# Sums of squares for five norms: from GpSimd additions to TensorE matmuls

### What does this kernel compute?

```python
def rmsnorm(h, g):
    hf = h.astype(jnp.float32)
    hf = hf * lax.rsqrt(jnp.mean(hf * hf, axis=-1, keepdims=True) + NORM_EPS)
    return (hf * g.astype(jnp.float32)).astype(h.dtype)
...
        x = x + g1x * fourier_mix(hx, ...)          # i == 0, the same for ctx
...
        x = x + g1x * rwkv_output(...)              # i == 1
        hx = rmsnorm(x, norm_g[i, 1]) * (1.0 + sc2x) + sh2x
        x = x + g2x * ec_moe(hx, ...)
...
    for l in range(DEPTH):                          # the second block
        x = x + mixed @ w_out[l]
        h2 = rms_norm(x, norm2[l])
        x = x + jnp.square(jax.nn.relu(h2 @ w_up[l])) @ w_down[l]
    return rms_norm(x, final_norm)
```

### Which lines change?

The additions on GpSimd and their semaphore are taken out. TensorE takes a matmul with ones for the squares of every one of the 8 tiles, accumulating in one bank: tile k-1 after the matmuls of tile k in the Fourier and the dense projections, tiles 2j-2 and 2j-1 in the middle of block j of the last four feed-forward blocks, the rest behind them. The dense projections rotate over 8 banks in place of 7, and their sums go to bank 0 in place of bank 7.

```diff
--- before.py
+++ after.py
@@ -424,7 +424,6 @@
         ex_filled, ex_drained, ex_drained_act = (sem(n) for n in ("ex_filled", "ex_drained", "ex_drained_act"))
 
         norm_dve, norm_act, norm_pe, norm_pool = (sem(n) for n in ("norm_dve", "norm_act", "norm_pe", "norm_pool"))
-        squares_added = sem("squares_added")
 
         late_summed, late_copied, late_turned, late_placed, late_ready = (sem(n) for n in ("late_summed", "late_copied", "late_turned", "late_placed", "late_ready"))
         mix_filled, mix_drained = sem("mix_filled"), sem("mix_drained")
@@ -903,21 +902,6 @@
                 if k == KT - 1:
                     m.then_inc(norm_pe, me.add("np"))
 
-            def added_squares(n, parts):
-
-                pe.wait_ge(squares_added, n)
-                for sq, b, cols in parts:
-                    mm(b[:, 0:cols], ones, sq[:, 0, 0:cols], 0, 2)
-
-            def last_squares(tiles, parts):
-
-                for k in tiles:
-                    pe.wait_ge(norm_act, me.t["na"].at(k + 1))
-                    for sq, b, cols in parts:
-                        m = pe.matmul(b[:, 0:cols], ones, sq[:, k, 0:cols], start=False, stop=(k == KT - 1))
-                m.then_inc(norm_pe, me.add("np"))
-                me.t["na"].n += KT
-
             def scaled(k):
 
                 pe.wait_ge(norm_dve, me.t["nd"].at(k + 1 - KT))
@@ -936,7 +920,7 @@
                     m = pe.transpose(b[0:in_.shape[1], at:at + rows], in_, ident[0:rows, 0:rows])
                 m.then_inc(filled, me.add("filled"))
 
-            def dense(segs, first=None, again=None):
+            def dense(segs, first=None, then=None):
 
                 pe.wait_ge(slab_loaded[me.slot()], me.landed())
                 w = me.next_slab()
@@ -944,21 +928,27 @@
                     for h, n in segs:
                         if me.reuses():
 
-                            pe.wait_ge(*(again or (drained, me.reused())))
+                            pe.wait_ge(drained, me.reused())
                         b = me.next_bank()
                         for k in range(KT):
                             if first and j == 0:
                                 first(k)
                             m = mm(b[:, 0:n], w[:, k, j * 128:(j + 1) * 128], h[:, k, :], k, KT)
                         m.then_inc(filled, me.add("filled"))
+                    if then:
+                        then(j)
+
                 pe.drain().then_inc(slab_used, 1)
 
-            def dense_summed(segs, parts, n):
+            def dense_summed(segs, parts):
+
+                def lagged(j):
+                    if 4 * half + j:
+                        square_sum(4 * half + j - 1, parts)
 
                 for half in range(2):
-                    dense(segs, again=(norm_dve, me.t["nd"].at(1)))
-                added_squares(n, parts)
-                last_squares([KT - 1], parts)
+                    dense(segs, then=lagged)
+                square_sum(KT - 1, parts)
 
 
             pe.wait_ge(tables_loaded, 64)
@@ -1091,8 +1081,9 @@
                     if part == 0:
                         m = mm(b[:, 0:n], w128[0:4, 128 * f:128 * f + 128], FM[0:4, :], 4, 5)
                     m.then_inc(filled, me.add("filled"))
-            added_squares(1, [(sqx, P[6], NX), (sqc, P[7], NC)])
-            last_squares([KT - 1], [(sqx, P[6], NX), (sqc, P[7], NC)])
+                if f:
+                    square_sum(f - 1, [(sqx, P[6], NX), (sqc, P[7], NC)])
+            square_sum(KT - 1, [(sqx, P[6], NX), (sqc, P[7], NC)])
             me.width = 8
 
             def moe(l, ctx):
@@ -1600,9 +1591,7 @@
             gate_product(KT)
             pe.wait_ge(*rk_done("dve", KT, "res"))
             me.first_bank()
-            me.width = 7
-            dense_summed([(Rx[:, 1:KT + 1, :], NX)], [(sqx3, P[7], NX)], 2)
-            me.width = 8
+            dense_summed([(Rx[:, 1:KT + 1, :], NX)], [(sqx3, P[0], NX)])
             moe(1, False)
             for b in (P[0], P[7]):
                 for k in range(KT):
@@ -1829,14 +1818,12 @@
 
                 pe.wait_ge(*at_done("act", l, "ot", len(ATTENTION) - 1))
                 me.first_bank()
-                me.width = 7
-                dense_summed([(OT, NX)], [(sq2, P[7], NX)], l * 2 + 3)
-                me.width = 8
+                dense_summed([(OT, NX)], [(sq2, P[0], NX)])
                 me.t["na"].n += 1
                 me.t["nd"].n += 2 * KT
                 pe.wait_ge(drained, me.first_bank())
 
-                def block_of(n, a, sums, b, ready=None, turned=None, made=None, last=True):
+                def block_of(n, a, sums, b, ready=None, turned=None, made=None, between=None, last=True):
 
                     def term(name, left, right, each=None):
 
@@ -1865,6 +1852,8 @@
                     term("p7", sums[2], b["t3"])
                     summed(2)
                     term("p5", sums[0], b["t1"])
+                    if between:
+                        between()
                     summed(3)
                     term("p6", sums[1], b["t2"])
                     if turned:
@@ -1893,9 +1882,15 @@
                         def rows_ready(second):
                             return lambda k: pe.wait_ge(ff_made, l * 48 + (24 * c + 3 * k + 1 + second))
 
-                        block_of(12 * c + 8 + j, down_weights(w), sum_down, rows_b, ready=rows_ready if j == 0 else None, made=l * 48 + (24 * c + 24) if j == 0 else None)
-                added_squares(l * 2 + 4, [(hx, P[7], NX)])
-                last_squares([KT - 2, KT - 1], [(hx, P[7], NX)])
+                        def tiles_summed():
+
+                            for k in (2 * j - 2, 2 * j - 1):
+                                square_sum(k, [(hx, P[7], NX)])
+
+                        block_of(12 * c + 8 + j, down_weights(w), sum_down, rows_b, ready=rows_ready if j == 0 else None, made=l * 48 + (24 * c + 24) if j == 0 else None,
+                                 between=tiles_summed if c and j else None)
+                for k in (KT - 2, KT - 1):
+                    square_sum(k, [(hx, P[7], NX)])
                 me.t["nd"].n += KT
 
 
@@ -2189,7 +2184,7 @@
             variance_roots(KT)
             affine(KT)
             tile_squares([(resx, sqx3)])
-            root(rstd, [(P[7], NX)])
+            root(rstd, [(P[0], NX)])
             act.wait_ge(late_ready, 2)
             shifts([(hx, 0)], 1, 1)
             moe(1, False)
@@ -2314,7 +2309,7 @@
                 rows_back(len(ATTENTION) - 1)
                 assert ak.rest() == 0
                 tile_squares([(resx, sq2)])
-                root(rstd2, [(P[7], NX)])
+                root(rstd2, [(P[0], NX)])
                 me.t["nd"].n += KT
                 for n in range(FF):
                     if n > FF - 4:
@@ -3125,18 +3116,6 @@
                 w = me.next_slab()
                 pool.tensor_tensor(wsum[0][:, 4 * half:4 * half + 4, :], w[:, 0:4, :], w[:, 4:8, :], ALU.add)
                 pool.tensor_tensor(wsum[1][:, 4 * half:4 * half + 4, :], w[:, 0:4, :], w[:, 4:8, :], ALU.subtract).then_inc(norm_pool, 1)
-            def squares_summed(tiles, parts):
-
-                for k in tiles:
-                    if k > 1:
-                        pool.drain()
-                    pool.wait_ge(norm_act, me.t["na"].at(k + 1))
-                    for sq in parts:
-                        m = pool.tensor_tensor(sq[:, 0, :], sq[:, 0, :], sq[:, k, :], ALU.add)
-                return m
-
-            me.t["na"].n = 1 + 2 * KT
-            squares_summed(range(1, KT - 1), [sqx, sqc]).then_inc(squares_added, 1)
             pool.wait_ge(rows_stored, 96)
             with pool.Fori(0, NE // 2) as i:
                 pool.wait_ge(index_ready, i + 1)
@@ -3198,16 +3177,9 @@
                     masked_scores(p, 1 - d, 2)
                 assert rk.rest() == 0
 
-            me.t["na"].n = 3 * (1 + 2 * KT)
-            squares_summed(range(1, KT - 1), [sqx3]).then_inc(squares_added, 1)
-
             me.t["slab"].n = SLABS - 2 * LAYER_SLABS - NE * EXPERT_SLABS // 2
-            me.t["na"].n += 2 * (1 + 2 * KT)
             with me.loop("layer", 2) as l:
                 me.t["slab"].n += 8
-                me.t["na"].n += 1
-                squares_summed(range(1, KT - 1), [sq2]).then_inc(squares_added, 1)
-                me.t["na"].n += KT + 1
 
                 def sums(a, s1, s2, s3, s4):
 
@@ -3235,10 +3207,6 @@
                         w = me.next_slab()
                         pool.wait_ge(ff_pe, l * FF + n)
                         sums(down_weights(w), *sum_down)
-                        if c and j:
-                            m = squares_summed([k for k in (2 * j - 2, 2 * j - 1) if k], [hx])
-                m.then_inc(squares_added, 1)
-                me.t["na"].n += KT
 
         if K.wrong:
             raise ValueError(f"counts of the loops: {sorted(K.wrong)}")
```

### What did one profiled run look like?

How to read it: one execution, slowest core, us unless ns; L and a number is a source line. 1 busy time by engine, 2 the same in 40 slices (tenths; PEclk the granted TensorE clock), 3 DMA queues, 4 the chain that set the end, 5 groups by cost and what they waited for, 6 DMA issues and landing times.

```text
span 4419.8 us, 93452 instructions
## 1 busy us (share of the span) xinstructions
PE 4002.8 (91%) x39960; PEld 2608.9 (59%) x39960; DVE 1730.6 (39%) x3445; ACT 871.4 (20%) x1893; POOL 707.4 (16%) x643
## 2 busy tenths in 40 slices
PE   5889999989888888888879999999999989999998
PEld 4534444455477777777534443447588854567887
DVE  2421121164555555455322222344354424525363
ACT  2200000020144344444110001215100011330001
POOL 4100000000033333232100000000234310003343
PEclk8989999999999999999889999999999999999999
DMA  8378878832100000000339998120122211102221
GB/s 327 146 297 312 334 296 333 335 160 89 60 12 12 12 8 12 12 12 12 120 157 429 428 429 363 46 76 1 56 78 80 93 65 58 39 20 77 82 91 39
DMA packets 54243, 619.75 MB, mean 140 GB/s; under 512 B 5648, under 2 KB 8976, under 8 KB 18320
## 3 DMA queue, kind: packets, MB, share of 16 engines
q1 hardware_dynamic: 49664, 599.41, 34.4%
q10 hardware_dynamic: 2448, 9.05, 0.6%
q0 software_dynamic: 1792, 6.29, 0.5%
HBM read 602.40 MB, written 12.32 MB: 139 GB/s over the span
## 4 chain that ended last, share of the span: by engine, by line
PE 43%; issue 42%; DVE 5%; DMA 4%; POOLq 3%; POOL 2%; ACT 1%; DVEq 0%; PEld 0%; SPq 0%; ACTq 0%; PEldq 0%
PE bank L896 28%; PE bank L1367 13%; DMA ring<-slabs 3%; POOL work L3215 1%; POOLq L3218 1%; POOLq L3216 1%; DVE work L2680 1%; POOLq L3132 1%; POOL work L3219 1%; DMA kv<-work 1%; PE bank L1414 1%; DVE work L2729 0%; DVE work L2728 0%; DVE work L2357 0%; DVE work L2712 0%
## 5 line engine op out<-in xcount | busy, mean ns | idle before, releaser
L896 PE MATMUL bank<-ring,work 128*32 128x256 f32 (+3 forms) x7002 | 764.5, 439 | 69.0 <-DMA ring<-slabs 56.9
L896 PE MATMUL bank<-work 128*128 128x256 f32 (+8 forms) x3590 | 780.6, 428 | 26.3 <-DVE work L3058 15.9
L896 PEld LDWEIGHTS bank<-work 128*128 128x128 f32 (+3 forms) x3590 | 499.2, 184 | 296.7 <-issue 215.9
L896 PEld LDWEIGHTS bank<-ring,work 128*32 128x32 f32 (+2 forms) x7002 | 317.6, 124 | 490.9 <-issue 387.6
L1367 PE MATMUL bank<-work 64*64 64x64 f32 x11520 | 420.1, 224 | 87.1 <-issue 67.4
L896 PE MATMUL bank<-work,ring 128*128 128x256 f32 (+1 forms) x1616 | 482.9, 457 | 14.9 <-DVE work L3077 5.1
L896 PE MATMUL bank<-hx,ring 128*128 128x512 f32 (+1 forms) x1344 | 484.0, 516 | 9.3 <-DVE hx L2372 7.3
L1367 PEld LDWEIGHTS bank<-work 64*64 64x64 f32 x11520 | 385.1, 139 | 125.8 <-issue 124.6
L896 PEld LDWEIGHTS bank<-work,ring 128*128 128x128 f32 x1616 | 307.4, 191 | 185.3 <-issue 135.3
L896 PEld LDWEIGHTS bank<-hx,ring 128*128 128x128 f32 x1344 | 257.1, 192 | 224.1 <-issue 200.2
L3191 POOL TENSOR_TENSOR work<-work,tabs_sb 128x256 f32<-128x256 f32 x288 | 226.1, 803 | 365.6 <-ACT work L2054 282.6
(11 more groups left out here) (321 smaller groups left out, 4720.9 us busy)
## 6 DMA issues: line engine op xcount, KB each, us to landing
ring<-slabs SPq DMA_DIRECT2D x228, 2048.0 KB, 9.7
work<-slabs SPq DMA_DIRECT2D x48, 2048.0 KB, 18.4
work<-kv SPq DMA_DIRECT2D x18, 384.0 KB, 3.0
kv<-work SPq DMA_DIRECT2D x2, 3072.0 KB, 15.7
kv<-work ACTq DMA_DIRECT2D x6, 512.0 KB, 17.8
work<-tabs ACTq DMA_DIRECT2D x1, 2176.0 KB, 8.3
resx<-xT SPq DMA_DIRECT2D x1, 2048.0 KB, 11.0
outT<-hx ACTq DMA_DIRECT2D x8, 256.0 KB, 2.6
```

The costliest lines, as they stand in the source:

```text
L896: return pe.matmul(out, lhsT, rhs, start=(k == 0), stop=(k == n - 1))
```

### How fast was the old version?

| what | value |
|---|---|
| time, median of 3 runs | 4424.87 us (4421.63 to 4440.41) |
| the profiled execution, its own time | 4421.63 us |
| its span in the profile | 4419.8 us |
| TensorE matmul busy | 4002.8 us (91%) |
| TensorE weight load busy | 2608.9 us (59%), overlaps the matmuls |
| VectorE busy | 1730.6 us (39%) |
| ScalarE busy | 871.4 us (20%) |
| GpSimd busy | 707.4 us (16%) |
| GpSimd additions of squares (line 3135), 40 of them | 30 in the tile work (34.4 us), 10 in the tile hx |
| mean granted TensorE clock | 0.961 of full speed |

### Did it help?

Slower: a run takes 0.64% more time than it did.

The changed kernel took 4460.98 us (median of 11 runs, 4448.03 to 4472.90) against 4428.55 us for the kernel before in the same comparison (11 runs, 4414.96 to 4447.77). The ratio is 1.0064 with a 95% interval of 1.0049 to 1.0080, that is 28 us slower (22 to 35 us). The ratios here are taken over all runs, so they can differ from the quotient of two medians by about 0.1%. The profiled executions have spans of 4448.3 us and 4419.8 us, at nearly the same granted clock (0.962 and 0.961).

A forecast was written before the change was run, and what follows sets the result against it. TensorE was taken to bound the kernel wherever the change acts: 7.7 us (Fourier mixer), 15.4 us (RWKV and attention outputs) and 10.3 us (down projections) sum to +33.4 us, 4424.9 to 4458. Forecast 4457 us, between 4446 and 4465.

The forecast's parts named there:

- TensorE bounds all the places: Where the change acts, TensorE is busy throughout at the full granted clock, GpSimd less than half of the time.
- The additions on GpSimd were not waited for: Layer 1 projection: square written at 3952.86, added by 3954.83, next about 7 us after the last; removing additions wins nothing.
- A matmul of 512 columns costs 0.86 us, the pair in the Fourier mixer 1.28 us: Price of matmuls with ones: two records of about 0.435 us per 512 columns; x and context pair about 1.28 us.
- The tail behind each stream keeps its count, and behind the feed-forwards the sum that falls away cost nothing: Per norm, tile 6 replaces the sum in the tail; the down projections' sum, done in a gap, cost nothing: 10.3 us added.
- Squares are ready before they are asked for, so no new wait arises: In the changed streams, squares are ready a tile earlier than asked for, so matmuls with ones add no new wait.
- Sum +33.4 us, 4458 us, forecast as 4457 us: Whole kernel: Fourier mixer 7.7, RWKV and two attention outputs 15.4, two down projections 10.3 us, on top of 4424.9 us.
- The way to end not slower: waits for weights and gathers take up the delay: Behind the first three places waits absorb the delay; only feed-forwards pay, some +10 us, 4435 us; chance of same 0.12.
- five places: The prediction's count of places where the change acts, all said to be bound by TensorE.

### Why was the prediction right, with a miscount beside it?

The main cause: 42 matmuls with the matrix of ones (36 of 512 columns and 6 of 256, each two records in the trace) went into streams of matmuls in which TensorE does not idle, and each costs its own length, 0.853 us for 512 columns. Two matmuls fewer stand behind the feed-forwards, so the trace has 80 records more and not 84. Measured in each profile from one instruction on ScalarE to a later one, six stretches grew by 7.74 us (Fourier mixer), 5.13 us (RWKV output), twice 5.12 us (attention projections) and twice 5.15 us (feed-forwards), 33.4 us in all. The whole was measured 28 us slower (22 to 35 us), ratio 1.0064 (1.0049 to 1.0080).

- *TensorE bounds all the places.* Right. With GpSimd's additions kept and only the matmuls, six in each stream, added to the kernel before, the stretches grew by the same 33.4 us, and the kernel was 1.0061 (1.0044 to 1.0078) of before. With neither additions nor matmuls they had the lengths of before to 0.01 us.
- *The additions on GpSimd were not waited for.* Right. In a projection one took 1.26 us, and the next square came about 7 us after the last. Taken away and replaced by nothing, they freed no time in any of the stretches where they ran. GpSimd's 48 us of busy time were worth nothing there.
- *A matmul of 512 columns costs 0.86 us, the pair in the Fourier mixer 1.28 us.* Right: 0.853 us (5.12 / 6) and 1.29 us (7.74 / 6). The row from which the price was taken, 37.01 us for 85 records, gives 0.87 us for two; 0.86 us is nearer to what was measured. That this is time of the columns, and not a price per instruction or per break of the stream, is shown by halving the columns of five of the six (0.43 us each) and by doubling the matmuls (66.9 us in the stretches, 70 us in the whole). The Trainium skill, page "FP8 and Floating Point Precision", section "TensorE Precision Notes", says that true FP32 takes 4 passes through the array. The trace agrees in this way: 0.853 us is 2047 periods of 2.4 GHz, the upper of the clock's two levels, which was granted in full in these stretches (1.00), and that is 4.0 for each of the 512 columns; no row shows the passes one by one.
- *The tail behind each stream keeps its count, and behind the feed-forwards the sum that falls away cost nothing.* Right. Behind the projection of layer 0 TensorE waits 0.58 us for the last square and then takes one matmul, as it does with neither additions nor matmuls, and from the last square to the root on ScalarE it is 1.94 us before and after. The feed-forwards paid for six matmuls, 5.15 us, although they run only five more: the sum's matmul lay in the wait for the last squares, which grew from 3.98 us to 4.83 us, and from the last block's first eviction to the root it is 8.62 us before and after.
- *Squares are ready before they are asked for, so no new wait arises.* Right: no matmul with ones inside a stream has idle time before it.
- *Sum +33.4 us, 4458 us, forecast as 4457 us.* The stretches give 33.4 us. The measured 4460.98 us stands against a median of 4428.55 us, 32 us apart (28 us by the ratio), where the forecast was 32 us over 4424.87 us. That the sum is met to 0.1 us in the stretches is the mechanism; that the whole is met to 4 us is within scatter.
- *The way to end not slower: waits for weights and gathers take up the delay.* This did not happen: its +10 us lies outside the measured 22 to 35 us, and with the matmuls doubled the delay came through as 70 us (55 to 84 us) for 66.9 us in the stretches.
- *Where it was off:* it spoke of five places where six are run; the terms of its sum counted six.

What stays open: the middle of the ratio (28 us) lies 5 us under the stretches, and with neither additions nor matmuls the kernel was 0.9988 (0.9973 to 1.0004) of before. The first interval holds the 33.4 us, the second holds a ratio of 1. If GpSimd's freed time gave the 5 us back elsewhere, the shortfall should be gone with the additions kept and the matmuls added; there it was 6 us (27 us measured). With columns halved it was 8 us (12 us measured for 19.6 us), and with matmuls doubled there was none. The same program against itself gave 1.0004 (0.9988 to 1.0021), and two profiles of it differed by 18.5 us, none of it in these stretches. Outside the six stretches the profiles with the additions take 4106, 4109 and 4125 us, those without them 4101, 4109, 4117 and 4126 us. So a gain elsewhere from the freed GpSimd is not shown, and one of a few microseconds is not ruled out.

### What carries over to other kernels?

Here an engine that idles beside a full TensorE added for nothing (40 additions, 48 us of busy time), and work given to the full stream was paid in full (33.4 us). So price such work by the spacing of its records in a full stretch, times the count, and leave out what lands in a gap, as the matmul over the sum did behind the feed-forwards. Where a change is under one per cent, measure stretches between the same two instructions in both traces: here they repeat to 0.01 us, while whole executions of one program scatter by 30 us. Doubling the suspected work is a short test of whether the delay reaches the end: here 66.9 us in the stretches came out as 70 us (55 to 84 us).

### What did the runs show that was not expected?

- Two profiles of the same program had spans of 4419.8 us and 4438.3 us. One wait for VectorE of 9.7 us near the start was in the second and not in the first, and the RWKV mixer took 933 us for 920 us at a granted clock of 0.94 for 0.96.
- The chain of work that ended last, split by engine, changed out of proportion. Before and after:

```profile
PE 43%; issue 42%; DVE 5%; DMA 4%; POOLq 3%; POOL 2%; ACT 1%; DVEq 0%; PEld 0%; SPq 0%; ACTq 0%; PEldq 0%
```

```profile
PE 70%; issue 14%; DVE 6%; DMA 5%; ACT 1%; DVEq 1%; PEld 1%; PEldq 0%; SPq 0%; POOLq 0%; ACTq 0%; POOL 0%
```

  GpSimd's 5% in the first would be 221 us of the span. Without its additions the six stretches were no shorter. In the kernel before, and also where the additions were kept and the matmuls added to it, the chain runs through GpSimd's additions and has one piece of "issue" 901 us long, time in which it followed no wait. It is about as long as GpSimd's idle time before its first addition of layer 0 (900.47 us). Shares of such a chain say little about what a change is worth.
